# Input projection of a hybrid trunk: float32 products replaced by three one-pass products of split operands, with the convolution's taps cut into portions

### Which function is being tuned?

```python
def token_mixer(u_lat, u_ctx, w_in, ...):            # per layer
    p_ctx = u_ctx @ (w_in if with_ctx_out else w_in[:, :SSD_IN_COLS])
    xs_c, bm_c, cm_c, dt_c = ssd_inputs(p_ctx, conv_w, conv_b, dt_bias)
    ...
    p_lat = u_lat @ w_in                             # (512, 1024) @ (1024, 5152)
    xs_l, bm_l, cm_l, dt_l = ssd_inputs(p_lat, conv_w, conv_b, dt_bias)
    ...
def ssd_inputs(proj, conv_w, conv_b, dt_bias):
    xbc = jax.nn.silu(depthwise_conv(proj[..., :XBC_DIM], conv_w, conv_b))      # 5 taps, 2048 columns
    ...
def mixer_output(proj, xs, y, ...):
    z = proj[..., SSD_IN_COLS:Z_END].astype(jnp.float32)
    y_ssd = rms_norm(y.reshape(b, l, D_SSD) * jax.nn.silu(z), ssd_norm_g).astype(proj.dtype)
    v = proj[..., Z_END:Z_END + D_CONF] * jax.nn.sigmoid(proj[..., Z_END + D_CONF:])
    v = jax.nn.silu(layer_norm(depthwise_conv(v, cm_dw_w, cm_dw_b), cm_ln_g, cm_ln_b))   # 31 taps
    return jnp.concatenate([y_ssd, v.astype(proj.dtype)], axis=-1) @ w_out
```

### Which lines change?

The rows and the weights are each written as a high part (a copy to fp32r on ScalarE) and a low part (the difference, on VectorE), and each product becomes three: high weight by high row, low by high, high by low. The weights come in half blocks of 128 columns in a ring of four (each 512 KB), beside rings of four for the high and the low parts. `z` becomes eight jobs: four pairs of half blocks, each by two halves of the row tiles. VectorE's 31 taps are cut into portions of `per_half` or `per_tile` between the subtractions of the weights. The `dt` jobs come after `z`. Several buffers move, the output projection's ring has four slots instead of five, and it starts to load after the last `xbc` job.

```diff
-WS = 5
+WS = 4
+HALF = KD * P
+Z_JOBS = 8
+LEAD = 3
-ARING = 3
+ARING = 4
...
     # SyncE
+                    while n < len(halves) and n <= needed(halves, kind, i) + 2 and needed(halves, kind, i) >= 0:
+                        what, hi_ = halves[n]
+                        if n >= 4:
+                            sp.wait_ge(*half_used(L, jobs, halves, n - 4))
...
+                            src = win[:, :, first:first + P]
+                        sp.dma_start(dst, src).then_inc(S(f"w_in{n % 4}"), 16)
...
     # TensorE
+                def split(n):
+                    pe.wait_ge(*W("wl_made", n + 1))
+                    return (whigh[:, n % 4, ...], wlow[:, n % 4, ...])
...
                     elif kind in ("g", "a", "xbc"):
                         if i == 0 and kind == "g":
                             pe.wait_ge(*W("act_job", jobs.index(("norm", NT - 1)) + 1))
-                            pe.wait_ge(*W("norm_dve", NT))
-                        wv = weights(where[kind, i // 2, 0]).rearrange("p (k n) -> p k n", k=KD)
+                            pe.wait_ge(*W("ul_made", NT))
+                        w_hi, w_lo = split(needed(halves, kind, i))
                         for s in (0, 1) if kind == "xbc" else segs(main):
                             for k in range(KD):
-                                m = pe.matmul(seg_banks(u, s), wv[:, k, (i % 2) * P:(i % 2 + 1) * P],
-                                              uT[:, k, SEG[s][0]:SEG[s][0] + SEG[s][1]], start=k == 0, stop=k == KD - 1)
+                                for c3, (w_, x_) in enumerate(((w_hi, uhi), (w_lo, uhi), (w_hi, ulo))):
+                                    m = pe.matmul(seg_banks(u, s), w_[:, k, :], x_[:, k, f],
+                                                  start=k + c3 == 0, stop=k == KD - 1 and c3 == 2)
                     elif kind == "z":
-                        for q in range(4):
-                            wv = weights(where["z", 0, q]).rearrange("p (k n) -> p k n", k=KD)
+                        n2 = needed(halves, kind, i)
+                        pe.wait_ge(*W("wl_made", n2 + 1))
+                        for q, t in enumerate(z_tiles(main, i)):
                             for k in range(KD):
-                                m = pe.matmul(PS[:, 2 * u + q // 2, (q % 2) * 256:(q % 2 + 1) * 256],
-                                              uT[:, k, i * P:(i + 1) * P], wv[:, k, :], start=k == 0, stop=k == KD - 1)
+                                for c3, (w_, x_) in enumerate(((w_hi, uhi), (w_lo, uhi), (w_hi, ulo))):
+                                    m = pe.matmul(dst, x_[:, k, f], w_[:, k, :, :],
+                                                  start=k + c3 == 0, stop=k == KD - 1 and c3 == 2)
...
     # ScalarE
+                def weights_high(upto):
+                    for h in range(cast[0], min(upto + 1, len(halves))):
+                        act.wait_ge(*half_in(L, h))
+                        if h >= 4:
+                            act.wait_ge(*half_used(L, jobs, halves, h - 4))
...
+                        act.copy(whigh[:, h % 4, f], whalf[:, h % 4, f]).then_inc(S("wh_made"), 1)
...     # after each job's copy out of PSUM
+                    if kind in ("g", "a", "z", "dt", "xbc"):
+                        weights_high(released(halves, kind, i) + (4 if kind == "z" else LEAD))
...
     # VectorE
+                def weights_low(h):
+                    dve.wait_ge(*W("wh_made", h + 1))
+                    TT(wlow[:, h % 4, f], whalf[:, h % 4, f], whigh[:, h % 4, f].bitcast(F32), ALU.subtract).then_inc(
+                        S("wl_made"), 1)
...
+                for h in range(LEAD + 2):
+                    weights_low(h)
...
-                for j in range(KD):
...                          # all 31 taps of block j, then the next
-                for j in range(early, XBC // P):
-                    taps(j)
+                ahead = halves.index(("xbc", 0)) + LEAD
+                per_half, per_tile = (9, 4) if main[0] == 0 else (7, 7)
+                for h in range(LEAD + 2, ahead):
+                    conv_steps(per_half)
+                    weights_low(h)
+                for j in range(XBC // P):
+                    if j == 2:
+                        dt_quantities()
+                    taps(j)
+                    conv_steps(per_tile)
+                    if ahead + j < len(halves):
+                        weights_low(ahead + j)
+                conv_steps(KD * K31)
```

More of the change, by code:

```diff
@@ L128, in first_order @@
         steps(2)
-    order.append(("dt", 0))
-    for t in main:
-        order.append(("z", t))
+    for i in range(Z_JOBS):
+        order.append(("z", i))
         turn()
         gate_rows()
-        steps(2)
-    order.append(("dtT", 0))
+        steps(1)
+    order.append(("dt", 0))
     for j in range(XBC // P):
@@ L141, in first_order @@
         if j == 1:
+            order.append(("dtT", 0))
+        if j == 4:
             order.append(("cum", 0))
@@ L147, in first_order, with weight_halves @@
     return order
-def weight_slots(order):
+def weight_halves(order):
     out = []
     for kind, i in order:
[L154 to L161, removed]
+        if kind in ("g", "a", "dt", "xbc"):
+            out.append((kind, i))
+        elif kind == "z" and i % 2 == 0:
+            out += [("z", i), ("z", i + 1)]
     return out
@@ L198, in build @@
     wslot = at("wslot", [P, WS, 2048], W0)
+    whalf = at("whalf", [P, 4, HALF], W0)
+    wlow = at("wlow", [P, 4, HALF], W0, F32R)
+    whigh = at("whigh", [P, 4, HALF], W0 + 4 * HALF * 4, F32R)
     o = W0 + WS * 8192
     U0 = o
-    uT = at("uT", [P, KD, T], U0)
+    uhi = at("uhi", [P, KD, T], U0, F32R)
     Y = at("Y", [P, NT, D], U0)
@@ L207, in build @@
     btok = at("btok", [P, NT, G * NS], o)
+    arow = at("arow", [P, 2, 512], X0 + ARING * 8192)
     o += NT * G * NS * 4
+    assert X0 + ARING * 8192 + 4096 <= o
     B0 = o
@@ L222, in build @@
     o += 2 * G * W5 * 4
+    L0 = o
+    uraw = at("uraw", [P, KD, T], L0)
+    ulo = at("ulo", [P, KD, T], L0, F32R)
+    o += KD * T * 4
     g31 = K31 // 2
@@ L227, in build @@
     vlo = at("vlo", [P, KD, PAD31], o, F32R)
+    xt = at("xt", [P, NT, D], o)
     o += KD * PAD31 * 4
@@ L239, in tmp @@
         return got, off
[L241 to L245, removed]
+    (junk,), _ = tmp(0, [("junk", [P, D])])
+    (prow, prowB), _ = tmp(14 * 1024, [("prow", [P, 4, P]), ("prowB", [P, P])])
+    (pre5, acc5), _ = tmp(0, [("pre5", [P, 2, W5 + 2 * g5]), ("acc5", [P, 3, W5])])
+    (grow,), rows_end = tmp(27 * 1024, [("grow", [2 * KD, P])])
+    off = B0
+    early = []
+    for name, shape in (("sg", [P, T]), ("asb", [P, T]), ("szt", [P, 2, T]), ("dtT", [2 * H, T])):
+        early.append(at(name, shape, off))
+        off += (int(np.prod(shape[1:])) * 4 + 31) // 32 * 32
+    sg, asb, szt, dtT = early
+    cacc_at = B0 + (2 * G * W5 * 4 - 2 * W31 * 4) // 32 * 32
+    cacc = at("cacc", [P, 2, W31], cacc_at)
+    assert off <= cacc_at
     assert rows_end <= room - 9 * NT * 2 * H * 4
@@ L250, in build @@
     D1, D2, D3, DTV, DA, EC, ER, ET, WDT = range(9)
-    (mean, sqb, rs), ln_end = tmp(31 * 1024, [("mean", [P, W31]), ("sqb", [P, 2, W31]), ("rs", [P, W31])])
+    (mean, sqb, rs), ln_end = tmp(14 * 1024, [("mean", [P, W31]), ("sqb", [P, 2, W31]), ("rs", [P, W31])])
     assert TMP + ln_end <= TMP + room - 9 * DTN * 4
[L254 to L257, removed]
+    dAm = at("dAm", [P, 2, 2, 512], L0)
+    E = at("E", [P, 2, 512], L0 + 8192)
+    xw = at("xw", [P, D], L0 + 12288)
+    hst = at("hst", [P, 2, D], L0 + 16384)
+    (SUL, GB, GA, otmp), ssd_end = tmp(0, [
+        ("SUL", [P, 2, 2, P]), ("GB", [P, 2, 512]), ("GA", [P, 2, 512]), ("otmp", [P, D])])
+    assert ssd_end == 14 * 1024
+    (szl,), szl_end = tmp(ssd_end, [("szl", [P, 2, D])])
     woh.append(at("woh3", [P, D], TMP + room - 4 * D, F32R))
     WOH = len(woh)
-    assert ssd_end + 2 * 4 * D <= room - 4 * D
-    (gpb, xres, xn2, u2T, rw, sm, aff), _ = tmp(0, [
-        ("gpb", [P, 2, D]), ("xres", [P, 2, D]), ("xn2", [P, NT, D]), ("u2T", [P, KD, P]),
+    assert szl_end <= room - 4 * D
+    xn2 = at("xn2", [P, NT, D], L0)
+    (gpb, xres, u2T, rw, sm, aff), late_end = tmp(0, [
+        ("gpb", [P, 2, D]), ("xres", [P, 2, D]), ("u2T", [P, KD, P]),
         ("rw", [P, KD, NE]), ("sm", [P, 4, NT]), ("aff", [P, NT, NE])])
@@ L299, in build @@
     topi_u, idg_u, ids_u, idxT_u = (b[:].bitcast(U32) for b in (topi, idg, ids, idxT))
[L301 to L304, removed]
+    assert late_end <= room - 4 * D
+    xr = at("xr", [P, NT, D], X0)
+    yt = at("yt", [P, NT, D], X0 + NT * D * 4)
+    gpb2 = at("gpb2", [P, 2, D], X0 + 2 * NT * D * 4)
     PS = nc.alloc_psum_tensor("PS", [P, 8, 512], F32)
@@ L326, in build @@
         jobs = [j for j in order if j[0] != "ada"]
-        LAYERS.append((L, main, order, jobs, weight_slots(order)))
+        LAYERS.append((L, main, order, jobs, weight_halves(order)))
     def gu(e, i):
@@ L373, in segs, with z_tiles @@
```

(175 more changed lines are left out.)

26 lines of the change are left out of this document (15 added, 11 removed).

### Where does the old version spend its time?

One profiled execution on the slowest core, in us unless ns is written; L12 is line 12 of the kernel. 1 busy time (PEld: TensorE's weight loads), 2 busy tenths in 40 slices (PEclk: granted clock), 3 DMA queues, 4 the chain that ended last, 5 costly groups with the idle time before them and its releaser, 6 DMA issues.

```text
span 3272.1 us, 33341 instructions
## 1 busy us (share of the span) xinstructions
PE 2750.0 (84%) x11611; PEld 1690.7 (52%) x11611; DVE 1986.9 (61%) x2478; ACT 1283.2 (39%) x1858; POOL 432.4 (13%) x478
## 2 busy tenths in 40 slices
PE   5999989677966999999998599897794987777783
PEld 3557655454854777777776348464563322222221
DVE  1998465886646899999996598748864111111112
ACT  3010222624555788778775401225353211111111
POOL 0221002441012210000001110005310000000001
PEclk9999999888977999999999799999896999999997
DMA  6655211003655999999997523010065999999996
GB/s 246 221 188 193 88 47 39 13 1 104 206 199 215 374 373 378 383 375 378 379 380 249 208 66 103 27 51 13 20 212 210 382 400 399 403 404 401 402 405 236
DMA packets 212366, 766.77 MB, mean 234 GB/s; under 512 B 18382, under 2 KB 60430, under 8 KB 212270
## 3 DMA queue, kind: packets, MB, share of 16 engines
q1 hardware_dynamic: 190631, 691.61, 55.2%
q0 software_dynamic: 18880, 68.30, 6.7%
q10 hardware_dynamic: 2759, 5.60, 0.5%
HBM read 727.66 MB, written 37.78 MB: 234 GB/s over the span
## 4 chain that ended last, share of the span: by engine, by line
PE 61%; DVE 13%; DMA 11%; SPq 8%; ACT 4%; issue 2%; POOL 0%; DVEq 0%; ACTq 0%; POOLq 0%
PE PS L929 23%; PE PS L703 16%; SPq L611 7%; DMA wraw<-in_exp_w_gate 6%; PE PS L888 6%; PE PS L715 4%; PE PS L976 3%; PE PS L636 2%; DVE cacc L1592 2%; DMA wraw<-in_exp_w_down 2%; DVE GB L1674 1%; PE PS L872 1%; DVE acc L1562 1%; PE PS L780 1%; PE PS L665 1%
## 5 line engine op out<-in xcount | busy, mean ns | idle before, releaser
L1802 DVE TENSOR_TENSOR wlo<-wr,whi 128x1408 fp32r<-128x1408 f32 (+1 forms) x427 | 593.9, 1454 | 53.9 <-ACT whi L1345 53.8
L703 PE MATMUL PS<-uT,wslot 128*128 128x512 f32 (+1 forms) x1792 | 622.1, 507 | 5.1 <-ACT uT L1176 4.7
L1345 ACT CAST whi<-wr 128x1408 fp32r<-128x1408 f32 (+1 forms) x432 | 507.9, 1241 | 44.5 <-PE PS L929 37.7
L703 PEld LDWEIGHTS PS<-uT,wslot 128*128 128x128 f32 x1792 | 341.9, 193 | 264.5 <-issue 230.3
L1592 DVE SCALAR_TENSOR_TENSOR cacc<-vT,par,cacc 128x783 f32<-128x783 f32 (+1 forms) x464 | 430.0, 927 | 16.5
L976 PE MATMUL PS<-wraw,selF 128*64 128x512 f32 (+1 forms) x1536 | 337.9, 581 | 104.1 <-DMA wraw<-in_exp_w_up 64.3
L976 PEld LDWEIGHTS PS<-wraw,selF 128*64 128x64 f32 x1536 | 105.6, 140 | 327.8 <-issue 187.1
L1876 DVE TENSOR_TENSOR gB<-PS,gB 64x1408 f32<-64x1408 f32 x16 | 25.9, 1616 | 368.6 <-ACT gB L1416 368.6
L2120 POOL TENSOR_TENSOR eps<-masks 128x1 f32<-128x1 f32 x64 | 41.1, 642 | 1363.0 <-DVE idg L1796 982.1
L929 PE MATMUL PS<-whi,shi 128*96 128x512 f32 (+1 forms) x768 | 207.2, 378 | 11.9 <-DVE slo L1818 11.9
L976 PE MATMUL PS<-wraw,hT 128*64 128x512 f32 x704 | 183.7, 611 | 31.8 <-DMA wraw<-in_exp_w_down 27.4
(11 more groups left out here) (282 smaller groups left out, 3819.8 us busy)
## 6 DMA issues: line engine op xcount, KB each, us to landing
wr<-in_exp_w_gate SPq DMA_DIRECT2D x128, 704.0 KB, 7.3
wr<-in_exp_w_up SPq DMA_DIRECT2D x128, 704.0 KB, 7.5
wr<-in_exp_w_down SPq DMA_DIRECT2D x176, 512.0 KB, 5.5
wraw<-in_exp_w_gate SPq DMA_DIRECT2D x64, 1408.0 KB, 22.9
wraw<-in_exp_w_up SPq DMA_DIRECT2D x64, 1408.0 KB, 24.6
wraw<-in_exp_w_down SPq DMA_DIRECT2D x80, 1024.0 KB, 20.8
aslot<-in_ada_w SPq DMA_DIRECT2D x43, 1024.0 KB, 6.8
wslot<-in_w_in SPq DMA_DIRECT2D x40, 1024.0 KB, 8.0
```

What stands on the lines that cost most here:

```text
L703: m = pe.matmul(seg_banks(u, s), wv[:, k, (i % 2) * P:(i % 2 + 1) * P], uT[:, k, SEG[s][0]:SEG[s][0] + SEG[s][1]], start=k == 0, stop=k == ...
L1345: act.copy(whi[:, slot, 0:width], wr[:, slot, 0:width]).then_inc(S("hi_made"), 1)
L1802: TT(wlo[:, slot, 0:width], wr[:, slot, 0:width], whi[:, slot, 0:width].bitcast(F32), ALU.subtract).then_inc(S("lo_made"), 1)
```

### What were the times without the change?

| What | us |
| --- | --- |
| Median of three runs (3265.13 to 3266.25) | 3265.67 |
| The profiled execution's own time | 3273.88 |
| Its span | 3272.1 |
| TensorE busy in the span | 2750.0 (84%) |
| VectorE busy in the span | 1986.9 (61%) |
| ScalarE busy in the span | 1283.2 (39%) |
| Input projection of layer 0, from the first product to the end of the last `xbc` job | 52.1 to 550.3 |
| The last of the 5-tap convolutions of layer 0 ends | 563.0 |
| Input projection of layer 1, first to last product's start | 1841.6 to 2212.3 |
| 31-tap convolution, middle taps (L1592), VectorE busy, both layers | 430.0 |

### What was expected?

The prediction took TensorE and VectorE to alternate as the limit, with VectorE's work setting the projections' ends. From 3265.7 us it took 78 for layer 0 and 40 for layer 1: about 3148 us, in 3105 to 3195.

### What happened to the run time?

The kernel now needs 2.6% less time.

The changed kernel takes 3182.9 us (median of four runs, 3178.9 to 3184.1) against 3266.0 for the kernel before in the same job: a ratio of 0.9741, 95% interval 0.9728 to 0.9754, so 83 us less. The forecast was 3148, or 118 less. The profiled execution has a span of 3180.8 us, against 3272.1; the execution in the profile of before took 3273.9 us, some 8 above the median, so differences of spans overstate the gain by about that.

What follows compares the result with a forecast made beforehand.

Steps and rivals of the forecast that it cites:

- the direction: Whole kernel: the changed kernel is faster with chance 0.91, the same 0.03, slower 0.06.
- The price of a product: Input projection: three one-pass products cost 0.36 us for 256 columns against 0.44, so a job falls to 8.3 us.
- strongest way to slower: Input projection: each 256-column pass waits for a 0.19 us weight load, 0.57 us a product, about 3290 us; slower 0.06.
- For TensorE alone: Input projections: 48 x 2 + 16 x 1.4 + 25, about 140 us saved on TensorE, not all of it arriving.
- VectorE as the limit: Input projections: VectorE's taps plus 98 weight subtractions of 1.22 us, 60 us a layer, set the ends.
- The sum for layer 0, 78 us: Layer 0: VectorE has 425 us of work from 52 us on, ending near 485 and not 563, saving 78.
- the delay of the first product: Both layers: splitting rows delays each first product by about 4 us, already included in the predicted ends.
- The sum for layer 1, 40 us (30 to 45): Layer 1: VectorE has 355 us from 1842 us, ending near 2200 and not 2225; with interleaving, 30 to 45 saved.
- better interleaving: Layer 1: better interleaving against stalls for half blocks, counted with VectorE's earlier end, leaves 30 to 45 us saved.
- The start of the sum: Whole kernel: the savings of 78 and 40 us were taken from a starting time of 3265.7 us.

### Why was the prediction right on the direction, and its gain too large?

**The main cause.** Two things made the kernel faster, and one held the gain down. Three one-pass products hold TensorE for less time than one float32 product (an `xbc` job 8.39 us instead of 10.32), and VectorE's taps no longer stand in one block ahead of TensorE. The new order of the taps alone, with float32 products, took the kernel from 3267.0 to 3239.6 us: 27 of the 83 us. The other 56 are the rest of the change, and the cheaper products are what made them possible: with float32 products and the new order TensorE was busy for 498 us of layer 0's window, and the changed kernel's whole window is 454 us, with TensorE busy for 424. VectorE's subtractions of weights then hold it back: cutting them to an eighth of their columns, with TensorE's work of the same shape, gave 3139.7 us, another 43 us. So they take back about a third of the 126 us that would be there without most of their work.

**The price of a product: right.** The prediction took a 256-column one-pass product from an unlike float32 row, eight loads and passes in 0.97 us, and put three passes at 0.36 us and a whole job at 8.3. Measured: 0.362 and 8.39. The prediction's strongest way to slower, 0.57 us a product if each pass waited for its own 0.19 us weight load, did not happen: passes start every 8.68 / 72 = 0.121 us while one load is recorded with 0.19, so loads run beside the passes. The Trainium skill, TensorE: Matmul & The Clock Gate, "The mechanism", says that TensorE pulls a load into the background weight buffer ahead of matmuls in flight. The spacing agrees. That section's list lets loads overlap only where the row group differs; these loads fill the whole array, and 0.121 us is shorter than one of them, so here the measurement decides.

For TensorE alone the prediction added up about 140 us; its busy time fell by 76 and 52, together 128. The measured prices give 76 for layer 0 and 62 for layer 1; the 10 missing there go with a granted clock of 0.92, where the kernel before had 0.97. (The sum names 256 `z` products in layer 0; there are 192, and its 25 us fits 192.)

The Trainium skill, FP8 and Floating Point Precision, "TensorE Precision Notes", gives a true float32 product four passes. The trace comes near it: 0.438 us for 256 columns is 3.6 times the 0.121 us of one pass.

**VectorE as the limit: right in kind.** The prediction let VectorE's list of work, with the subtractions added to it, set the end of each projection. Leaving out a third of TensorE's products took 87 and 67 us of its busy time in the two layers and only 28 us of the kernel's (3155.1 us); most of the difference became waits for VectorE. In layer 0 it is the limit only by a little: of the 40 us that the short subtractions took from VectorE there, 11 came off the time, against 29 of 37 in layer 1.

**The sum for layer 0, 78 us: 68 measured.** The step that failed is that VectorE would work through its 425 us from 52 us on without a gap and end near 485. Its work was less than forecast, 405 us from 52 us on; half of the difference is that the forecast counted 49 subtractions a layer where there are 41 (50 us and not 60). Yet it ended at 497: it stood idle for 40 us, 19 of them for casts of weights not yet made and 10 for copies of TensorE's results. The forecast also put the delay of the first product at 4 us; it was 8.6 in each layer. All six subtractions of rows and the first of weights, 1.2 us each, stand on VectorE ahead of it. The timeline of the kernel before, then of the one after (start, duration, engine, line):

```profile
48.51 2.84 DVE L1574 TENSOR_SCALAR uT<-PS,scl,modc 128x128 f32<-128x128 f32 x8 [0.46 <-PE PS L636]
...
52.14 2.07 PE L703 MATMUL PS<-uT,wslot 128*128 128x256 f32 x6 [2.19 <-ACT uT L1176]
```

```profile
57.01 2.41 DVE L1664 TENSOR_TENSOR ulo<-uraw,uhi 128x1024 fp32r<-128x1024 f32 x2
...
59.34 3.49 DVE L1670 TENSOR_TENSOR wlow<-whalf,whigh 128x1024 fp32r<-128x1024 f32 x3
...
60.71 0.55 PE L752 MATMUL PS<-uhi,whigh 128*128 128x256 f32 x1 [8.76 <-DVE wlow L1670]
```

**The sum for layer 1, 40 us (30 to 45): 24 measured.** The prediction took 25 from VectorE's load and added up to 20 for better interleaving. That addition is the step that failed. The 25 came out nearly, and by luck: from the first product's old place on, 12 us into the window, VectorE's work was 329 us and not 355, and 31 us of idle time used up the difference and what interleaving might have brought. Interleaving was worth 20 us there while TensorE was the limit, as the run with the taps in portions alone shows (395.6 to 375.4 us); with the cheap products VectorE became the limit, and the whole change ended at 371.9. Two gains on two engines did not add: with VectorE as the limit, what the better order and the cheaper products spared TensorE shortened the layer only in part.

**The start of the sum: 8 us.** The forecast read the ends of the stages from an execution of 3273.9 us and took its savings from the median of 3265.7. Those 8 us, the 10 missing in layer 0 and the 16 in layer 1 are the 35 us between 118 and 83.

**What stays open.** The 56 us belong to the rest of the change as a whole (products, half blocks, `z` in eight jobs, the splitting); its parts were not run apart. Nor was a subtraction on GpSimd tried, which was busy for 24 of 372 us in layer 1.

### What carries over to other kernels?

When a product is made cheaper by splitting its operands, write down the splitting engine's whole list of work in that stage beside TensorE's; the stage ends with the longer list plus its gaps, and gains on the two engines need not add. The size of the portions between the splits decides whether that engine idles: with the same total work, 4 and 12 wide taps instead of 7 and 7 (7 and 7 instead of 9 and 4 in layer 0) cost 61 us, because a split can run ahead of its product only as far as the ring and the order of the casts let it. Here a short pass was priced within 1% from a row of another type with the same streaming length and load (0.97 us for eight, against 0.121 us for one).

### What did the runs show of the hardware that was not expected?

A wait cost TensorE more than its length. In the kernel after, it was busy for 1.50 of the 6.50 us before 1991.5 us, and the granted clock was 0.51 for the next 4 us (the lower of the two levels, 1.2 GHz) before it returned to 1.00; windows as above:

```profile
1985.00:1991.50 6.50, 1.50 (x7) 1.53 (x8) 6.15 (x12) 6.46 (x12) 0.00 (x0) 0.79 0.30 81
1991.50:1995.70 4.20, 4.20 (x22) 4.20 (x21) 4.06 (x6) 2.39 (x4) 0.00 (x0) 0.51 0.00 0
1995.70:2001.60 5.90, 5.90 (x29) 4.88 (x28) 5.69 (x8) 0.00 (x0) 0.00 (x0) 1.00 0.01 1
```

The chain from 1941 to 2060 us has that job at 10.29 us and a later one at 8.40, so the slow stretch cost 1.9 us:

```profile
1991.51 10.29 PE PS L752 x48
...
2012.78 8.40 PE PS L752 x48
```

A subtraction on VectorE can be held up by GpSimd: the one at 83.0 us took 2.18 us while GpSimd's multiply ran (from 82.11, 1.99 us for two), against a median of 1.225 for all. It is no single case. In the kernel after, with two products and with the taps later, 30 full-size subtractions began inside such a multiply (3, 11 and 16), and all 30 ended 1.08 us after the multiply did, having taken 1.41 to 2.20 us; with no GpSimd instruction beside it none took over 1.23 us. The short subtractions show the same: 0.29 us at most by themselves, but the nine that began inside a multiply all ended 0.15 us after it, and eight of them took 1.16 to 1.25 us. So in these runs VectorE's subtraction waited for the multiply to end.
